# Attention scores in plain fp32, two heads at a time in the two row halves of the TensorE array

## The edit

The scores are formed by plain fp32 matmuls, whose operands are neither split nor stacked. Transposing a half gives, in the 128 partitions, two heads of 64 rows each; ScalarE copies it to SBUF once, scaled, as fp32. The heads 2k and 2k+1 then lie in rows 0 to 63 and rows 64 to 127, and their matmuls over 64 rows each are issued in one group, alternating between the two halves: one head into bank 4, the other into bank 5. Both are issued at the first head's slot. The slots of the index heads are moved so that a pair shares one. Other items take the bank whose last item has the lower slot; each item waits for the item before it on its own bank. VectorE's `turn_rest` and GpSimd's zeroing of the rest tiles go.

```diff
-        out += [(t, "IX", h) for h, t in enumerate((10, 10, 11, 11, 12, 13, 13, 14))]
+        out += [(t, "IX", h) for h, t in enumerate((10, 10, 11, 11, 13, 13, 14, 14))]
...
+    for it in flat:
+        if it.first:
+            it.mate = next(o for o in flat[it.i + 1:] if o.second)
+            put(it, 4)
+            put(it.mate, 5)
+        elif not it.second:
+            put(it, min(last, key=lambda n: last[n].slot if last[n] else 0))
...
-        stat = [mb(f"stat{i}", [P, 4, SEQ], F32R) for i in range(2)]
-        twice = [mb(f"twice{i}", [P, 4, SEQ], F32R) for i in range(2)]
-        rest = [mb(f"rest{i}", [P, 4, SEQ], F32R) for i in range(2)]
+        qT = [mb(f"qT{i}", [P, 2, SEQ]) for i in range(2)]
+        kT = [mb(f"kT{i}", [P, 2, SEQ]) for i in range(2)]
...
-                    for odd in range(2):
-                        r, o = slice(HD * odd, HD * odd + HD), slice(HD * (1 - odd), HD * (1 - odd) + HD)
-                        src = S[r, :].rearrange("p (k t) -> p k t", k=2)
-                        f = scale if isinstance(scale, float) else scale[r]
-                        if name not in STACKED:
-                            act.activation(dst[o, odd:4:2, :], src, ACT.Copy, scale=f)
-                        ins = act.activation(dst[r, odd:4:2, :], src, ACT.Copy, scale=f)
-                    ins.then_inc(qk_hi, 1)
+                    dst = (qT if name in ("qa", "qb", "iq", "fq", "dq") else kT)[half]
+                    act.activation(dst[:].rearrange("p k t -> p (k t)"), S, ACT.Copy, scale=scale_of(name)).then_inc(read_a, 1)
...
-                def turn_rest(it):
...
                 def score_bank(it):
 
-                    if it.i >= 2:
-                        was = FLAT[it.i - 2]
-                        pe.wait_ge(read_sem(was), was.read)
-                    return bank[4 + it.i % 2]
...
+                    if it.after:
+                        pe.wait_ge(read_d if it.after.reader == "d" else read_a, it.after.read)
+                    return bank[it.bank]
...
+                    r, q, k = slice(HD * (h % 2), HD * (h % 2) + HD), qT[h // 4][:, h % 4 // 2, :], kT[h // 4][:, h % 4 // 2, :]
...
                 def scores(it):
-                    pe.wait_ge(read_d, max(t.read for t in ITEMS[b] if t.kind == "TR" and t.what in halves_of(it)))
-                    S = score_bank(it)
-                    st, m1, m2 = operands(it)
+                    pe.wait_ge(read_a, max(t.read for t in ITEMS[b] if t.kind == "TR" and t.what in halves_of(it)))
+                    S = [score_bank(it), score_bank(it.mate)]
+                    (st0, mv0), (st1, mv1) = operands(it), operands(it.mate)
...
-                        pe.matmul(S[:, 0:P], st[:, 0:P], m1[:, 0:P], start=True, stop=False)
-                        pe.matmul(S[:, 0:P], st[:, 0:P], m2[:, 0:P], start=False, stop=True)
-                        pe.matmul(S[:, P:SC], st[:, P:SEQ], m1, start=True, stop=False)
-                        pe.matmul(S[:, P:SC], st[:, P:SEQ], m2, start=False, stop=True).then_inc(scored, 1)
+                        pe.matmul(S[0][:, 0:P], st0[:, 0:P], mv0[:, 0:P], start=True, stop=True)
+                        pe.matmul(S[1][:, P:SC], st1[:, P:SEQ], mv1, start=True, stop=True)
+                        pe.matmul(S[0][:, P:SC], st0[:, P:SEQ], mv0, start=True, stop=True).then_inc(scored, 1)
+                        pe.matmul(S[1][:, 0:P], st1[:, 0:P], mv1[:, 0:P], start=True, stop=True).then_inc(scored, 1)
```

More of the change, by code:

```diff
@@ L124 @@
     pass
-STACKED = ("qa", "kb", "iq", "fq", "dq")
 def halves_of(it):
@@ L148, in plan @@
             it.m_odd = kind in ("SM", "SB") and m % 2 == 1
-            it.reader = "a" if kind in ("IX", "CU") else "d"
+            it.reader = "d" if kind in ("SM", "SB") else "a"
+            it.first = kind in ("IX", "SM", "SB") and (what if kind == "IX" else what[1]) % 2 == 0
+            it.second = kind in ("IX", "SM", "SB") and not it.first
             reads[it.reader] += 1
@@ L168, in plan, with put @@
             flat.append(it)
+    count, last = 0, {4: None, 5: None}
+    def put(it, bank):
+        nonlocal count
+        count += 1
+        it.scored, it.bank, it.after, last[bank] = count, bank, last[bank], it
+    for it in flat:
[5 more added lines that the diff above has]
+            put(it, min(last, key=lambda n: last[n].slot if last[n] else 0))
     return items, flat
@@ L225, in build @@
         y_cols = [t.rearrange("p a c -> p (a c)").rearrange("p (k t) -> p k t", k=4) for t in y]
-        stat = [mb(f"stat{i}", [P, 4, SEQ], F32R) for i in range(2)]
-        twice = [mb(f"twice{i}", [P, 4, SEQ], F32R) for i in range(2)]
-        rest = [mb(f"rest{i}", [P, 4, SEQ], F32R) for i in range(2)]
+        qT = [mb(f"qT{i}", [P, 2, SEQ]) for i in range(2)]
+        kT = [mb(f"kT{i}", [P, 2, SEQ]) for i in range(2)]
+        ya_hi, ya_lo = mb("ya_hi", [P, 4, SEQ], F32R), mb("ya_lo", [P, 4, SEQ], F32R)
         score = [mb(f"score{i}", [P, SC]) for i in range(2)]
@@ L245, in build @@
             late_prob = [late.enter_context(nc.sbuf_tensor(f"late_prob{i}", [P, SC], F32)) for i in range(2)]
-        yT_hi, yT_lo = [twice[0][:], xT_hi[:, 4:8, :]], [twice[1][:], xT_lo[:, 4:8, :]]
-        dk_twice = mb("dk_twice", [P, SEQ], F32R)
-        dk_rest = mb("dk_rest", [P, 2, SEQ], F32R)
+        yT_hi, yT_lo = [ya_hi[:], xT_hi[:, 4:8, :]], [ya_lo[:], xT_lo[:, 4:8, :]]
+        dkT = mb("dkT", [P, SEQ])
         dk_rows = mb("dk_rows", [P, TT, 2 * HD])
-        ik_twice, ik_rest = twice[1][:, 0, :], rest[1][:, 0:2, :]
+        ikT = kT[1][:, 0, :]
         dv = mb("dv", [P, TT, HD])
@@ L367, in build @@
         read_a = sem("read_a")
-        qk_hi = sem("qk_hi")
-        zeroed = sem("zeroed")
         heads_squared = sem("heads_squared")
@@ L633, in _ @@
         def _(pool):
[L634 to L640, removed]
             for n in range(2):
@@ L670, in _ @@
                     pool.wait_ge(unit_used, BASE["F0"] + FFN_UNITS)
-                    zero_rest()
                     pool.dma_start(tri_ge, a["consts"][:, C_GE:]).then_inc(tri_in, 16)
@@ L933, in sum_rows @@
                 def sum_rows(it):
-                    act.wait_ge(scored, it.i + 1)
-                    act.activation(ncum[:, 0:P], bank[4 + it.i % 2][0:NH, 0:P], ACT.Copy, scale=-1.0)
-                    act.activation(ncum[:, P:SC], bank[4 + it.i % 2][0:NH, 0:SEQ], ACT.Copy, scale=-1.0).then_inc(read_a, 1)
+                    act.wait_ge(scored, it.scored)
+                    act.activation(ncum[:, 0:P], bank[it.bank][0:NH, 0:P], ACT.Copy, scale=-1.0)
+                    act.activation(ncum[:, P:SC], bank[it.bank][0:NH, 0:SEQ], ACT.Copy, scale=-1.0).then_inc(read_a, 1)
@@ L938, in turn @@
                 def turn(it):
                     name, half = it.what
[L941 to L944, removed]
-                        return
-                    if name == "ik":
-                        act.activation(ik_twice, S[:, 0:SEQ], ACT.Copy).then_inc(qk_hi, 1)
-                        return
@@ L949, in turn @@
-                    scale = scale_of(name)
-                    dst = stat[half] if name in STACKED else twice[half]
-                    for odd in range(2):
-                        r, o = slice(HD * odd, HD * odd + HD), slice(HD * (1 - odd), HD * (1 - odd) + HD)
-                        src = S[r, :].rearrange("p (k t) -> p k t", k=2)
-                        f = scale if isinstance(scale, float) else scale[r]
-                        if name not in STACKED:
-                            act.activation(dst[o, odd:4:2, :], src, ACT.Copy, scale=f)
-                        ins = act.activation(dst[r, odd:4:2, :], src, ACT.Copy, scale=f)
@@ L958, in turn @@
-                    ins.then_inc(qk_hi, 1)
+                    act.wait_ge(scored, it.scored)
+                    S = bank[it.bank]
+                    if name in ("dk", "ik"):
+                        act.activation(dkT[:] if name == "dk" else ikT, S[:, 0:SEQ], ACT.Copy,
+                                       scale=hg[:, 3:4] if name == "dk" else 1.0).then_inc(read_a, 1)
+                        return
+                    dst = (qT if name in ("qa", "qb", "iq", "fq", "dq") else kT)[half]
@@ L1012, in relu @@
                 def relu(it):
-                    act.wait_ge(scored, it.i + 1)
+                    act.wait_ge(scored, it.scored)
                     if it.ix >= 2:
                         act.wait_ge(indexed, it.ix - 1)
-                    act.activation(soft[it.ix % 2][:], bank[4 + it.i % 2][:, 0:SC], ACT.Relu,
+                    act.activation(soft[it.ix % 2][:], bank[it.bank][:, 0:SC], ACT.Relu,
                                    scale=HD ** -0.5).then_inc(read_a, 1)
@@ L1023, in y_round @@
                         act.wait_ge(unit_used, BASE[ph] + 2 * PROJ)
-                    else:
-                        act.wait_ge(scored, HEADS[15 if b == 0 else 23].i + 1)
                     k = slice(2 * n, 2 * n + 2)
@@ L1406, in soften @@
```

(48 more changed lines are left out.)

## The program it belongs to

```python
# block 1
s_own = jnp.einsum('bhqd,bhld->bhql', qc, k_own) * scale            # moba, 8 heads, softmax
z = jnp.einsum('bhqd,bhsd->bhqs', qc, k) * scale                    # stick breaking, 8 heads
# block 2
logits = jnp.einsum('bqhd,bkhd->bhqk', q, k) * scale                # fox, 8 heads, softmax
s_idx = jax.nn.relu(jnp.einsum('bqhd,bkd->bqhk', q_idx, k_idx) * idx_scale)   # index, 8 heads, one shared key
logits = jnp.einsum('bqhd,bqkd->bhqk', q, k_sel) * scale            # dsa, 8 heads, one shared key
```

## The kernel as it stood

| what | before |
|---|---|
| median time | 1119.05 us |
| profiled execution, its own time | 1119.48 us |
| span of the profiled execution | 1117.7 us |
| TensorE matmul busy (share of the span) | 1112.3 us (100%) |
| VectorE busy | 782.2 us (70%) |
| ScalarE busy | 619.9 us (55%) |
| share of TensorE in the chain that ended last | 96% |
| granted TensorE clock, mean | 1.0 of full speed |
| TensorE's waits before score matmuls, in all | 0.6 us, one wait |

### One profiled run, no edit

The page is one execution under the profiler, slowest core; times in us unless marked ns, Lnnn a source line. Parts: engine busy times, 40 slices in busy tenths (PEclk is TensorE's granted clock), DMA queues, the critical chain, the costliest instruction groups (busy, mean ns, idle before and its releaser), DMA issues.

```text
span 1117.7 us, 14822 instructions
## 1 busy us (share of the span) xinstructions
PE 1112.3 (100%) x5830; PEld 943.7 (84%) x5830; DVE 782.2 (70%) x1102; ACT 619.9 (55%) x819; POOL 57.7 (5%) x105
## 2 busy tenths in 40 slices
PE   9999999999999999999999999999999999999998
PEld 8888888888888888888888888888888788888887
DVE  6777754766887777775477777457898686777742
ACT  5556532677566456553356655337787854655530
POOL 1000000100000000000000000011343000000000
PEclk9999999999999999999999999999999999999999
DMA  9765565644454566555565655557643455665550
GB/s 316 251 189 188 188 243 191 210 153 148 161 190 158 182 213 189 188 188 188 188 207 184 189 193 188 189 151 254 225 147 122 151 173 173 183 189 190 191 183 38
DMA packets 142580, 208.01 MB, mean 186 GB/s; under 512 B 9296, under 2 KB 100584, under 8 KB 142512
## 3 DMA queue, kind: packets, MB, share of 16 engines
q1 hardware_dynamic: 139408, 198.07, 54.3%
q0 software_dynamic: 3088, 9.00, 2.4%
q10 hardware_dynamic: 16, 0.00, 0.0%
HBM read 205.98 MB, written 2.65 MB: 187 GB/s over the span
## 4 chain that ended last, share of the span: by engine, by line
PE 96%; ACT 2%; DVE 1%; issue 1%; DMA 0%; SPq 0%
PE banks L1801 26%; PE banks L1662 16%; PE banks L1663 16%; PE banks L1664 16%; PE banks L1799 14%; PE banks L1734 1%; PE banks L1684 1%; PE banks L1960 1%; PE banks L1905 1%; ACT w_hi L745 0%; PE banks L1990 0%; DVE w_lo L1126 0%; PE banks L1938 0%; DMA x<-in_x 0%; PE banks L1987 0%
## 5 line engine op out<-in xcount | busy, mean ns | idle before, releaser
L1126 DVE TENSOR_TENSOR w_lo<-raw,w_hi 128x2048 fp32r<-128x2048 f32 x186 | 422.7, 2275 | 170.5 <-ACT w_hi L745 170.0
L745 ACT ACTIVATE w_hi<-raw 128x2048 fp32r<-128x2048 f32 x186 | 352.5, 1897 | 115.7 <-PE banks L1664 112.1
L1801 PE MATMUL banks<-xT,w_hi 128*128 128x512 f32 x1280 | 313.6, 391 | 0.0
L1801 PEld LDWEIGHTS banks<-xT,w_hi 128*128 128x128 f32 x1280 | 232.7, 189 | 43.3
L1662 PE MATMUL banks<-w_hi,xT 128*128 128x512 f32 (+1 forms) x464 | 183.2, 395 | 0.0
L1664 PE MATMUL banks<-w_hi,xT 128*128 128x512 f32 (+1 forms) x464 | 179.4, 387 | 0.0
L1663 PE MATMUL banks<-w_lo,xT 128*128 128x512 f32 (+1 forms) x464 | 179.2, 386 | 0.0
L1799 PEld LDWEIGHTS banks<-xT,w_lo 128*128 128x128 f32 x1280 | 169.8, 191 | 9.5
L1799 PE MATMUL banks<-xT,w_lo 128*128 128x256 f32 x1280 | 173.5, 283 | 0.0
L1662 PE MATMUL banks<-w_hi,hT_hi 128*128 128x512 f32 x352 | 137.3, 390 | 0.0
L1664 PE MATMUL banks<-w_hi,hT_lo 128*128 128x512 f32 x352 | 137.0, 389 | 0.0
(11 more groups left out here) (315 smaller groups left out, 906.5 us busy)
## 6 DMA issues: line engine op xcount, KB each, us to landing
raw<-in_ffn_w_gate SPq DMA_DIRECT2D x88, 512.0 KB, 4.0
raw<-in_ffn_w_up SPq DMA_DIRECT2D x88, 512.0 KB, 5.0
raw<-in_ffn_w_down SPq DMA_DIRECT2D x88, 512.0 KB, 4.3
raw<-in_w_in SPq DMA_DIRECT2D x76, 512.0 KB, 4.5
raw<-in_w_out SPq DMA_DIRECT2D x16, 512.0 KB, 4.1
raw<-in_w_branch_moba SPq DMA_DIRECT2D x4, 512.0 KB, 4.4
raw<-in_w_branch_sb SPq DMA_DIRECT2D x4, 512.0 KB, 5.1
raw<-in_w_branch_a SPq DMA_DIRECT2D x4, 512.0 KB, 4.0
```

What stands on the lines that cost most here:

```text
L745: act.activation(w_hi[u % SLOTS][:, 0:n], raw[u % RAWS][:, 0:n], ACT.Copy).then_inc(hi_done, 1)
L1126: dve.tensor_tensor(w_lo[r][:, 0:n], raw[r][:, 0:n], w_hi[u % SLOTS][:, 0:n], ALU.subtract).then_inc(lo_done, 1)
L1801: m = pe.matmul(bank[b + s], mh, xT[:, k].rearrange("p a s -> p (a s)"), start=k == 0, stop=k == KC - 1)
```

## Timing with the edit

The kernel needs nearly the same time, 0.13% more.

The changed kernel takes 1120.53 us (median of 20 runs, 1120.42 to 1121.04), the kernel before 1119.09 us (20 runs, 1118.93 to 1119.42): 1.4 us more, ratio 1.0013 with a 95% interval of 1.0007 to 1.0019. The change is real and small.

The account below looks back on a forecast made before the run. TensorE was taken to bound the kernel everywhere, busy 1112.3 of 1117.7 us. Pairs at about 0 (-2 to +2 us) and waits of 1 to 2 us, less 0.6 us, gave 1120.0 us, likely 1115.0 to 1128.0 us.

Parts of the forecast that it names:

- The row halves overlap as the column halves do: In the score matmuls, two heads of a pair run at once, like weighted sums in column halves, which take 0.80 us.
- the likeliest case: Over the 20 pairs of heads, TensorE time changes by about 0, within -2 to +2 us.
- the forecast for that case, 1130 us: Score pairs without row overlap: 1.3 us plus mode change against 0.92 us, 0.5 us for each of 20, 1130 with waits.
- The cost of a pair: TensorE time of two heads' scores: 0.8 us beside other plain fp32 work, about 1.0 us among projections, against 0.92 before.
- larger weight loads: In the score matmuls, loading 128 instead of 64 weight columns may add 0.1 us.
- The borders: Among projections, a pair pays for entering and leaving fp32: about 1.0 us instead of 0.8 us.
- The waits: TensorE waits because a pair needs both banks: 1 to 2 us over the fox, stick-breaking and dsa pairs, less 0.6 us.
- 0.6 us that goes: TensorE's wait before scores in the kernel before, 0.6 us, which the change would remove.
- the third fox head's: Its scores, at 819.17 us, would wait for the second head's read, ending near 820.9; VectorE's 1.4 us saving covers most.
- What the change takes from VectorE and ScalarE is off the path: Removing low parts and doubled copies saves no time directly, since TensorE bounds the kernel everywhere.

## Looking back

### Why the prediction was right in its sum, and where its steps were wrong

The forecast was 1120.0 us and the kernel takes 1120.53 us, 1.4 us more than before. The sum came out right, but two of its terms were off in opposite directions: the pairs were forecast at about 0 us, at most 2 us, and cost 2.3 us; the new order was forecast to cost 0.4 to 1.4 us of waits, and order and copies gave back about 0.8 us. That these two misses nearly cancel is luck. That the row halves overlap, on which the forecast rested, is not.

The main cause: a pair of heads in plain fp32 costs TensorE more than two heads in split fp32r did. TensorE is busy from end to end, so this goes straight into the time. With the changed kernel's copies, banks and order, but eight fp32r matmuls over all 128 rows for a pair in place of four plain fp32 ones over 64 rows (the low parts left out, so that only its time counts), the kernel took 1118.24 us: the plain fp32 pairs cost 2.3 us, 0.115 us for each of 20. All the rest of the change, the lighter copies and the new order, gave back about 0.8 us, since the kernel with the old matmuls is that much under the 1119.05 us of the kernel before, measured beside it (ratio 0.9992, 95% interval 0.9983 to 1.0001, so that this gain is at the edge of what can be told). The two parts add up to the measured change by construction; the lengths of the two mixers bear them out on their own, with 2.28 us for the matmuls and 0.86 us gained by the rest.

Point by point:

- "The row halves overlap as the column halves do", the condition of the likeliest case, was right. With both heads read from the same 64 rows the kernel took 1133.42 us, 0.64 us more for each pair. That is nearly the 0.65 us which a second copy of a pair's matmuls adds where both halves are used, so the second head was almost free. Without the overlap the kernel would have been some 14 us slower than before; the forecast for that case, 1130 us, had the sign and most of the size. The page TensorEngine Tiling (Array Packing) of the Trainium skill says, under Key Properties, that different tiles can load weights and multiply in parallel; the two heads' starts 0.01 us apart agree.
- The cost of a pair was the term that was mis-sized. The forecast gave 1.0 us among projections and 0.8 us beside other plain fp32 work, about 0 over 20 pairs, and 0.1 us more that larger weight loads might add; its range of 2 us leaves this 0.1 us out, which would be 2 us over 20 pairs. Among projections a pair took 1.05 us, 0.85 us of it between the first score matmul and the next projection and 0.20 us at the borders. The borders are as forecast, and the 0.85 us is 0.05 us more than the 0.80 us of weighted sums in the column halves, which is all that is left for the weight loads. Beside other plain fp32 work the forecast of 0.8 us failed: a block with the fp32 transposes of a head's attention weights and a pair takes 1.39 us, and one with those transposes alone 0.33 to 0.34 us, so behind the transposes, where 8 of the 20 pairs stand, a pair costs 1.05 us as well. It paid for entering again though the work ahead of it was already fp32. Only where a pair came directly behind the weighted sums, which use the column halves, did it cost 0.84 us, and that happens once.
- What was missing is whose the borders are: the forecast put them down to entering and leaving plain fp32, and the runs put them down to the shape. As fp32r over 64 rows, the pairs still started 0.31 us after the last projection and held the next one back 0.33 us, where 0.23 us is usual and plain fp32 had shown 0.32 and 0.34 us; the same four matmuls over all 128 rows had no gap, and the kernel was 2.8 us faster with them (1109.03 against 1111.80 us). This fits the pairs behind the transposes too, which are fp32 but use the full array. What the type alone costs at a border stays open, since no run has plain fp32 pairs over 128 rows; the transposes start without a gap, 0.23 us behind a projection, and hold the next one 0.31 to 0.32 us. The page TensorEngine Tiling (Array Packing) of the Trainium skill says, under Key Properties, that changing the tiling mode drains the engine; the 0.14 us a pair of this difference is consistent with that, but no run shows that it is a drain.
- The waits were forecast at 1 to 2 us more, less 0.6 us that goes. The wait that the forecast took as its example, the third fox head's, did not come: its bank was read 1.6 us before the pair needed it, the second head being scored a slot earlier and VectorE having no low parts to take ahead of it (which of the two did it was not separated). One wait for banks came, 0.34 us, at the fourth fox pair. On the other side more went than the 0.6 us listed: in the new order with the old matmuls, the first mixer took 1.10 us less than before and the second 0.24 us more. The 1.10 us are two losses of the kernel before: the block with the listed wait took 1.62 us where one like it takes 0.79 us, and another block 1.29 us where its like take 1.03 us. In sum the order and the copies gain 0.86 us instead of losing.
- "What the change takes from VectorE and ScalarE is off the path" was right of the kernel before but missed what the new order needs. With the old split scores and copies put into the new order, the kernel took 1138.63 us, 19.5 us slower than before: TensorE waited 14.4 us more, up to 3.6 us at a time and mostly for VectorE's low parts, and lost about 5 us, by estimate, at half its clock behind three of these waits. With the same order and as many matmuls, but one ScalarE copy of 0.60 us and no low parts, it took the 1118.24 us told above. The lighter copies are what lets the pairs run almost without waits; they are a condition of the order, not a gain beside it.

What stays open: how the 0.20 us that a pair loses inside (0.85 us against 0.65 us of stream) divides between its first weight loads and its last pass. No run here separates them.

### What to carry to other kernels

On an engine that is busy from end to end, price a replacement by the distance from the last matmul ahead of it to the second one behind it, not by its own stream: here the stream of a pair was 0.27 us cheaper (0.65 against 0.92 us) and the 0.40 us around and inside it made the pair dearer. Short blocks in another shape of the array paid at nearly every entry here, also behind work of their own type, so gather them or leave them in the shape of their neighbours. And where a change lightens another engine and reorders the work as well, the two have to be tried together: the order with the old copies cost 19.5 us.

### What the runs showed of the hardware that was not expected

Two plain fp32 matmuls in the two row halves overlap almost wholly: 0.65 us for 768 moving columns, where the same columns through one row half took 0.64 us more. Entering the row halves showed a gap of 0.08 to 0.09 us and leaving them one of 0.10 to 0.11 us in plain fp32 and in fp32r alike. Four fp32r matmuls over 128 rows, two of 128 and two of 256 columns, took 0.46 us, and eight of the same sizes 0.92 us: 0.115 us each on average for 192 columns, where a projection moves 512 in 0.23 us. Four such matmuls in the row halves, 0.43 us, were hardly shorter than the 0.46 us over all rows, and with their borders longer (0.61 us). In the run with the new order and the old copies TensorE's clock fell to 1.2 GHz behind waits of 2.2, 2.2 and 3.6 us and stayed up behind one of 2.6 us.
